# Tiles that TensorE reads are moved to multiples of 1024 bytes of a partition

### What is the reference?

```python
h = _rmsnorm(x, a_norm)
xb, gate = split(h @ a_w_in)                      # 2048 -> 2 x 2560
xb = _causal_depthwise_conv(xb, a_conv_w, a_conv_b)
y = _rg_lru(xb, ...)                              # 10 blocks of 256 x 256, twice, a scan
x = x + (y * silu(gate)) @ a_w_out                # 2560 -> 2048
k, v = split(_rmsnorm(x, kv_norm) @ w_kv)         # 2048 -> 2 x 2048
q, gate = split(_rmsnorm(x, b_norm) @ b_w_in)     # 2048 -> 2 x 2048
o = _stick_breaking_attention(q, k, v)            # 16 heads of 128
x = x + (o * silu(gate)) @ b_w_out                # 2048 -> 2048
return _rmsnorm(x, final_norm)
```

### What does the change do?

The small tables are declared first, then an unused piece of 192 bytes, then `rb` and the large rings and tiles. `y_hi`, `y_lo`, `o_hi` and `o_lo`, which follow `x_lo`, move with it. Within `mem1` and `mem3` the tiles that TensorE reads come ahead of those with odd lengths. `last_hi` and `last_lo` are no tiles of their own any more but the first four tiles of `x_hi` and of `x_lo`. Instructions, their order and their waits are the same.

```diff
@@ -79,6 +79,7 @@
 WT_OFF = {0: 0, 1: 512, 3: 896, 2: 1024}
 BANK_COLS = ((4, 0, 512), (5, 512, 512), (6, 1024, 256))
 I_ORDER = (3, 2, 0, 1)
+LINE_GAP = 192
 LOG1P_TERMS = (1 / 17, 1 / 15, 1 / 13, 1 / 11, 1 / 9, 1 / 7, 1 / 5, 1 / 3)
 
 
@@ -88,16 +89,13 @@
         def sb(name, shape, dt=F32, scope=ctx):
             return scope.enter_context(nc.sbuf_tensor(name, shape, dt))
 
+        def gap(name, size, scope=ctx):
+            sb(name, [P, size // 4], F32, scope)
+
         def sem(name):
             return ctx.enter_context(nc.semaphore(name))
 
 
-        stage = sb("stage", [P, RING, 512])
-        w_hi = sb("w_hi", [P, RING, 512], F32R)
-        w_lo = sb("w_lo", [P, RING, 512], F32R)
-        x_hi = sb("x_hi", [P, KD, S], F32R)
-        x_lo = sb("x_lo", [P, KD, S], F32R)
-        rb = sb("rb", [P, S])
         ident = sb("ident", [P, P])
         ones = sb("ones", [P, P])
         cT = sb("cT", [P, NC])
@@ -109,6 +107,13 @@
         rs_tok = sb("rs_tok", [P, TT])
         small = sb("small", [P, 3, TT])
         ss5 = sb("ss5", [P, TT, 5])
+        gap("after_small", LINE_GAP)
+        rb = sb("rb", [P, S])
+        stage = sb("stage", [P, RING, 512])
+        w_hi = sb("w_hi", [P, RING, 512], F32R)
+        w_lo = sb("w_lo", [P, RING, 512], F32R)
+        x_hi = sb("x_hi", [P, KD, S], F32R)
+        x_lo = sb("x_lo", [P, KD, S], F32R)
 
 
         with ExitStack() as mem12:
@@ -120,14 +125,14 @@
                 rows_b = sb("rows_b", [P, P], F32, mem0)
                 rows_g = sb("rows_g", [P, P], F32, mem0)
             with ExitStack() as mem1:
-                xbp = sb("xbp", [P, 2, S + 4], F32, mem1)
-                xc = sb("xc", [P, 2, S], F32, mem1)
                 xc_hi = sb("xc_hi", [P, 2, S], F32R, mem1)
                 xc_lo = sb("xc_lo", [P, 2, S], F32R, mem1)
+                xc = sb("xc", [P, 2, S], F32, mem1)
                 gate = sb("gate", [P, 2, S], F32, mem1)
                 rbuf = sb("rbuf", [P, 2, S], F32, mem1)
                 tbuf = sb("tbuf", [P, 2, S], F32, mem1)
                 abuf = sb("abuf", [P, 2, S], F32, mem1)
+                xbp = sb("xbp", [P, 2, S + 4], F32, mem1)
             with ExitStack() as mem2:
                 x1 = sb("x1", [P, 2, S], F32, mem2)
                 sq = sb("sq", [P, 2, S], F32, mem2)
@@ -137,8 +142,6 @@
             o_lo = sb("o_lo", [P, HEADS, S], F32R, mem34)
             x1_f = sb("x1_f", [P, 4, S], F32, mem34)
             with ExitStack() as mem3:
-                masked = sb("masked", [P, S], F32, mem3)
-                seen = sb("seen", [P, P], F32, mem3)
                 q_hi = sb("q_hi", [P, 2, S], F32R, mem3)
                 q_lo = sb("q_lo", [P, 2, S], F32R, mem3)
                 k_hi = sb("k_hi", [P, 2, S], F32R, mem3)
@@ -147,15 +150,16 @@
                 v_lo = sb("v_lo", [P, TT, 2 * P], F32R, mem3)
                 sg = sb("sg", [P, 2, S], F32, mem3)
                 kf = sb("kf", [P, 2, S], F32, mem3)
-                keep = sb("keep", [P, 1284], F32, mem3)
-                wgt = sb("wgt", [P, 1280], F32, mem3)
                 wt_hi = sb("wt_hi", [P, 1280], F32R, mem3)
                 wt_lo = sb("wt_lo", [P, 1280], F32R, mem3)
+                wgt = sb("wgt", [P, 1280], F32, mem3)
+                masked = sb("masked", [P, S], F32, mem3)
+                seen = sb("seen", [P, P], F32, mem3)
+                keep = sb("keep", [P, 1284], F32, mem3)
             with ExitStack() as mem4:
                 x2 = sb("x2", [P, TT, D], F32, mem4)
                 g_fin = sb("g_fin", [P, D], F32, mem4)
-                last_hi = sb("last_hi", [P, 4, 512], F32R, mem4)
-                last_lo = sb("last_lo", [P, 4, 512], F32R, mem4)
+        last_hi, last_lo = x_hi[:, 0:4, :], x_lo[:, 0:4, :]
         ib = xbp[:, :, 3:3 + S]
 
         ps = [ctx.enter_context(nc.psum_tensor(f"ps{b}", [P, S], F32)) for b in range(8)]
```

### What does the profiler show before the change?

The page is one execution under the profiler, slowest core; times in us unless marked ns, Lnnn a source line. Parts: engine busy times, 40 slices in busy tenths (PEclk is TensorE's granted clock), DMA queues, the critical chain, the costliest instruction groups (busy, mean ns, idle before and its releaser), DMA issues.

```text
span 1712.9 us, 25540 instructions
## 1 busy us (share of the span) xinstructions
PE 1698.3 (99%) x8607; PEld 1445.6 (84%) x8607; DVE 908.6 (53%) x1688; ACT 799.0 (47%) x1622; POOL 228.1 (13%) x219
## 2 busy tenths in 40 slices
PE   8999999999999999999999999999999999999998
PEld 6888888888887888888889898888989898898888
DVE  5667666666675333354646455454645455453323
ACT  7555566666554233244445444453544444432223
POOL 0121121112211010121001010111101011113100
PEclk9999999999999999999999999999999999999999
DMA  5333333333332222223232222222232222323223
GB/s 184 101 99 99 97 98 92 96 89 97 105 99 92 95 95 92 92 82 104 78 95 79 91 87 80 86 81 90 82 94 81 86 91 75 99 74 111 90 95 136
DMA packets 155910, 162.22 MB, mean 95 GB/s; under 512 B 9608, under 2 KB 147032, under 8 KB 155736
## 3 DMA queue, kind: packets, MB, share of 16 engines
q1 hardware_dynamic: 155864, 161.63, 30.4%
HBM read 157.39 MB, written 4.19 MB: 94 GB/s over the span
## 4 chain that ended last, share of the span: by engine, by line
PE 98%; ACT 1%; DVE 0%; DMA 0%; issue 0%; POOL 0%; SPq 0%; POOLq 0%; DVEq 0%; ACTq 0%
PE ps L355 96%; PE ps L476 1%; DMA xraw<-in_x 0%; PE ps L531 0%; PE ps L384 0%; POOL y_lo L1168 0%; DVE rbuf L976 0%; ACT w_hi L589 0%; PE ps L391 0%; ACT abuf L673 0%; DVE w_lo L834 0%; DVE tbuf L972 0%; ACT L673 0%; ACT rbuf L661 0%; ACT tbuf L670 0%
## 5 line engine op out<-in xcount | busy, mean ns | idle before, releaser
L355 PE MATMUL ps<-x_hi,w_hi 128*128 128x512 f32 x1408 | 550.9, 391 | 0.0
L355 PE MATMUL ps<-x_hi,w_lo 128*128 128x512 f32 x1408 | 548.1, 389 | 0.0
L355 PE MATMUL ps<-x_lo,w_hi 128*128 128x512 f32 x1408 | 548.1, 389 | 0.0
L837 DVE SCALAR_TENSOR_TENSOR w_lo<-stage,cT,w_hi 128x256 fp32r<-128x256 f32 x416 | 230.6, 554 | 504.1 <-ACT w_hi L593 503.5
L591 ACT ACTIVATE w_hi<-stage,cT 128x256 fp32r<-128x256 f32 x416 | 211.8, 509 | 486.1 <-PE ps L355 485.8
L355 PEld LDWEIGHTS ps<-x_hi,w_lo 128*128 128x128 f32 x1408 | 264.3, 188 | 55.3
L355 PEld LDWEIGHTS ps<-x_hi,w_hi 128*128 128x128 f32 x1408 | 264.4, 188 | 54.6 <-issue 0.7
L355 PEld LDWEIGHTS ps<-x_lo,w_hi 128*128 128x128 f32 x1408 | 264.4, 188 | 54.2 <-issue 0.5
L834 DVE TENSOR_TENSOR w_lo<-stage,w_hi 128x512 fp32r<-128x512 f32 x160 | 127.8, 800 | 251.8 <-ACT w_hi L589 251.8
L589 ACT ACTIVATE w_hi<-stage 128x512 fp32r<-128x512 f32 x160 | 100.8, 632 | 272.7 <-PE ps L355 271.1
L839 DVE SCALAR_TENSOR_TENSOR w_lo<-stage,cT,w_hi 128x256 fp32r<-128x256 f32 x416 | 213.4, 513 | 0.0
(11 more groups left out here) (161 smaller groups left out, 1995.8 us busy)
## 6 DMA issues: line engine op xcount, KB each, us to landing
stage<-in_a_w_in SPq DMA_DIRECT2D x160, 256.0 KB, 2.7
stage<-in_b_w_in SPq DMA_DIRECT2D x128, 256.0 KB, 2.6
stage<-in_w_kv SPq DMA_DIRECT2D x128, 256.0 KB, 2.6
stage<-in_a_w_out SPq DMA_DIRECT2D x80, 256.0 KB, 2.5
stage<-in_b_w_out SPq DMA_DIRECT2D x64, 256.0 KB, 3.0
out<-x SPq DMA_DIRECT2D x8, 512.0 KB, 3.3
xraw<-in_x SPq DMA_DIRECT2D x3, 1024.0 KB, 11.7
stage<-in_a_w_r SPq DMA_DIRECT2D x10, 256.0 KB, 3.0
```

What stands on the lines that cost most here:

```text
L355: mm = pe.matmul(dst, a, b, start=start and n == 0, stop=stop and n == 2, skip_group_check=not check)
L837: nc.vector.scalar_tensor_tensor(w_lo[:, slot, 0:256], stage[:, slot, 0:256], cT[:, col:col + 1], f(w_hi[:, slot, 0:256]), ALU.mult, ALU.s ...
```

### How long did it take before?

| | |
|---|---|
| time, median of 3 runs | 1715.51 us (1715.21 to 1716.79) |
| the profiled execution, span | 1712.9 us |
| TensorE matmuls (PE), busy | 1698.3 us, 99%, 8607 instructions |
| TensorE weight loads (PEld), busy | 1445.6 us, 84% |
| VectorE (DVE), ScalarE (ACT), GpSimd (POOL), busy | 53%, 47%, 13% |
| mean granted clock of TensorE | 0.999 |
| DMA | 162.22 MB, 30.4% of 16 engines |

### What happened to the run time?

The edit hardly moved the run time (-0.46%).

The changed kernel takes 1707.69 us (median of 4 runs, 1707.25 to 1708.08), against 1715.64 us before; the ratio is 0.9954, with a 95% interval of 0.9942 to 0.9966. It is 8 us faster, where 58 were forecast.

What follows compares the result with a forecast made beforehand. The prediction took TensorE to bound the kernel. Excess over bare columns of 55, 18, 13 and 29 us summed to 115 us; half, 58 us, was taken off, giving 1658 us, range 1603 to 1710.

Steps and rivals of the forecast that it cites:

- TensorE's pace alone sets the end: Whole kernel: TensorE is busy 1698.3 of 1712.9 us, so the change pays only if matmuls follow each other sooner.
- the y and o stages had a worse pace than the x stage: 512-column matmuls: 232 ns with y moving and 236 with w against o, versus 226 with x; tiles start elsewhere within 1024 bytes.
- The smaller case named beside the forecast: Only the y and o stages fall to the rate of the x stage; gain about 11 us, no chance given.
- The step that failed: All matmul stages: the 13, 19, 23 and 15 ns above columns are largely the reading of rows straddling memory lines.
- The largest term of its sum: Matmuls with x moving: 4224 times 13 ns of excess, 55 us.
- The term of 18 us: Matmuls with y moving: 960 times 19 ns of excess, 18 us.
- The term of 13 us: 512-column matmuls with w moving against o tiles as weights: 576 times 23 ns of excess, 13 us.
- The term of 29 us: Matmuls of 256 columns: 1920 times 15 ns of excess, 29 us.
- Taking half of a sum: Of the 115 us in all, half was taken, 58 us, as some excess would be weight loads and not addresses.

### Why was the prediction wrong?

It forecast 1658 us, with a range of 1603 to 1710; the time is 1707.7 us. The direction was right, and the gain was 8 us where 58 were forecast. The time does lie inside the range, near its upper end, because the range reached down to a gain of 5 us; that says nothing for the mechanism.

**The main cause of the gain** is that the moving and the stationary operand of the matmuls of stage 2 (y moving past the weights w) now start at the same place modulo 256 bytes. Before, y lay at 832 and the weights at 128 past a multiple of 1024, a difference of 704, or 192 modulo 256, and a matmul followed the last after 233 ns; now it is 227 ns. Over 960 matmuls that is 5.7 us by the start times of the traces. With 64 unused bytes ahead of y in the old layout, which move y and all that is declared behind it, and leave x and w in place, the kernel took 1709.8 us, and stage 2 was as fast as after the whole change. With y alone at 192 in the new layout, which restores the old difference modulo 256, it took 1713.5 us, and the 5.7 us of stage 2 were back. The rest of the gain is the same effect on the 240 matmuls with xc moving (1.6 us) and the 576 of stage 4 with 512 columns of w moving past o (1.1 us), less 0.6 to 0.7 us that 288 matmuls of 256 columns lost.

**What held.** TensorE's pace alone sets the end; its busy time fell by 6.6 us and the span by 6.8. That the y and o stages had a worse pace than the x stage because of where their tiles lie was right, though not that an odd start as such is what costs. The smaller case named beside the forecast, in which only the y and o stages fall to the pace of x, was priced at 11 us and is the nearest to what happened, in part by luck: it is 5.8 us for y and 5.8 for stage 4, where 5.7 and 1.1 were measured, and the 1.6 us of xc stand in none of its terms, nor in any other of the prediction.

**The step that failed** is the reading of everything above the bare columns as the price of odd starts: "I take the excess to be largely the reading of rows that straddle lines of memory". A matmul of 512 columns took 227 ns where its columns are 213, and the prediction charged those 13 or 14 ns to the address. The largest term of its sum, 55 us for the 4224 matmuls with x moving, measured nothing: 227 ns before with x and w at 128, 227 ns after with both at 0, and 227 ns with every tile at 64, where the kernel took 1707.6 us. The excess was also visible before as about the same at half the columns (120 against 107 ns, 13 ns; the prediction itself had 15 ns there and 13 with x moving), so it did not grow with the memory that a row reads. That speaks against straddled lines, and the prediction didn't use its two numbers so. The Trainium skill, "TensorE: Matmul & The Clock Gate", section "Back-to-back issue gap", gives N / 2.4 + 2.5 ns for isolated matmuls at the full clock, 216 ns for 512 columns, and says that in a stream of load and matmul pairs the spacing is set by both. The first figure isn't met in any large stage here (227 ns at best). That both operations set the spacing agrees with the runs: with the weights alone moved by 64 bytes, the matmuls for which they are loaded went from 227 to 233 ns.

**The sizes of the other terms.** The term of 18 us for the 960 matmuls with y moving measured 5.7, since of 19 ns only 6 depended on the layout. The term of 13 us for the 576 with w moving past o measured 1.1, for that reason and for a second one: the 212 matmuls in 50 us were taken as 236 ns each, but 16 transposes ran in the same stretch, which the count of that one line leaves out. All matmuls of TensorE in it, before:

```profile
1600.00:1650.00 50.00, 50.00 (x228) 1.00 0.27 91
```

By start times the distance was 229 ns. The term of 29 us for the 1920 matmuls of 256 columns measured about -0.7: those with x stationary didn't change, and those with o stationary went from 118 to 120 ns. Taking half of a sum doesn't mend it when its largest term is of another nature; the evidence on layout was the differences between stages (6 ns, and 2 by start times), and a sum of those alone gives 960 x 6 + 576 x 2, 7 us.

**What in the layout counts** was wrong as well, and the name of the change shares it: multiples of 1024 bytes aren't needed. The pace of 512-column matmuls in long streams, by the moving operand's start less the stationary one's, in bytes modulo 256 (the starts are given modulo 1024):

| difference | distance | seen with |
|---|---|---|
| 0 | 227 ns | x before; x, y, xc and w against o after; the same with all tiles at 64; y at 896 with w at 128; w at 128 with o at 896 |
| 32 | 233 ns | xc at 928 with w at 128 |
| 64 | 229 ns | y at 832 with w at 0; x at 0 with w at 192; w at 128 with o at 832; w at 64 with o at 0 |
| 128 | 232 ns | x at 0 with w at 128; w at 128 with o at 0 |
| 192 | 233 ns | y before; x at 0 with w at 64; y at 192 with w at 0; w at 192 with o at 0 |
| 224 | 233 ns | xc before (864 with w at 128) |

A stream needs a few matmuls to settle to this pace. In stage 3 of the kernel after, when 512 columns follow the shorter matmuls of the attention or of the values, the first distances with x moving are 280, 232 and 231 ns in the median of 36 cases, and 227 only from the fourth or fifth on. The 48 matmuls of 512 columns with k moving and q stationary stand in such a place, right behind matmuls of 256 columns. They take 233 ns in the mean before and after, at a difference of 0 in both, so the table does not hold for them (start in us, kernel after):

```profile
1016.95 0.40 PE L359 MATMUL ps<-k_hi,q_hi 128*128 128x512 f32 x1
1017.18 0.40 PE L359 MATMUL ps<-k_lo,q_hi 128*128 128x512 f32 x1
1017.42 0.39 PE L359 MATMUL ps<-k_hi,q_lo 128*128 128x512 f32 x1
1017.65 0.34 PE L359 MATMUL ps<-k_hi,q_hi 128*128 128x384 f32 x1
```

With the weights alone at 128 past a multiple of 1024 and all other tiles on multiples, the kernel took 1739.6 us, 32 us more than the changed one; shifting all tiles together by 64 cost nothing. The changed kernel gains because it puts the tiles at one place, and not because that place is round. What the two operands share in the hardware isn't shown by the traces; they show that the pace of a stream of loads and matmuls depends on this difference. The Trainium skill, same page, section "Step-by-step: what each phase is for", speaks of two independent read ports of TensorE, one for the moving operand and one for weight loads. If that is read as the place of the one being of no matter to the pace of the other, these runs don't agree: 227 ns became 233 when the weights alone moved by 64 bytes.

### What carries over to other kernels?

Where TensorE sets the end with a load for every matmul, compare the distance from start to start between stages that do the same shape: a few ns between them is the part that a layout may give back. The 14 ns above the bare columns, at 512 columns, no layout tried here gave back. Keep moving and stationary operands of 512 float32r columns at starts that differ by a multiple of 256 bytes (0 and 768 were tried), and look out for small tables or odd-length tiles declared between them: 64 bytes of padding were worth 5.9 us here, and 64 bytes ahead of the wrong tile cost 31. When a stretch is counted by one line of code, count the other lines that ran in it too.

### What did the runs show of the hardware that was not expected?

- The difference of the two starts matters with its sign: weights at 64 past the moving rows' place gave 233 ns, at 192 past it 229.
- At 256 columns another difference is best: with w moving and x stationary the distance was 120 ns at 0, 118 at 64, 119 at 128 and 115 at 192 (the last by one profiled execution of the faster group). Since 512 columns want 0 and 256 columns 192, no one place of the weights suits both kinds of this kernel; a ring of its own for the 256-column units wasn't tried.
- With a third of the weight loads of stage 2 cut in half (and their matmuls writing half the rows, in another order), the mean distance went from 227 up to 230 ns, with single distances from 224 to 236 ns, and that kernel took 1710.3 us in one run. So the 14 ns above the columns aren't the same in every stream; how to be rid of them stays open.
- With the weights alone at 192 the executions fell into two groups, around 1712 and around 1721 us, at the same granted clock of 0.999 (0.998 in one). In no other layout did the executions lie more than 3.5 us apart; the six with 64 bytes ahead of y fell at 1708.5 to 1708.9 and at 1710.7 to 1711.5 us.
- At the change from shorter matmuls to 512 columns the first distances were 280, 232 and 231 ns before the stream settled at 227.
